# Stores of y and the next loads of x moved from SyncE's queue to ScalarE's

## The chip, the cores and the metric

One Trainium2 chip, all 8 cores. Each core works on one batch element of 4096 tokens and runs the same program; the cores exchange nothing. The metric is device time in microseconds of the slowest core; smaller is better.

## The reference

A decoder layer: a half-step SwiGLU feed-forward, a mixing block (causal pooling beside retention), a second half-step SwiGLU, a norm before each and one at the end.

```python
for l in range(DEPTH):                      # DEPTH = 1, D_MODEL = 1024, SEQ = 4096, BATCH = 8
    h = h + 0.5 * swiglu(rmsnorm(h, ffn1_norm[l]), ffn1_w1[l], ffn1_w3[l], ffn1_w2[l])   # D_FF = 2816
    u = rmsnorm(h, mix_norm[l])
    proj = u @ w_in[l]                      # pool input, q, k, v, g: 5 x 512 columns
    a = pool_mixer(u_pool, pool_w[l], pool_scale[l])
    b = retention(q, k, v, g, ret_norm[l])  # q and k rotated, chunks of 128 tokens
    h = h + jnp.concatenate([a, b], axis=-1) @ w_out[l]
    h = h + 0.5 * swiglu(rmsnorm(h, ffn2_norm[l]), ffn2_w1[l], ffn2_w3[l], ffn2_w2[l])
return rmsnorm(h, final_norm)
```

## The kernel before

A core cuts its 4096 tokens into 8 tiles of 512, and each tile into four row groups of 128 tokens. The tile's residual h (four row groups of 128 x 1024 f32, 512 KB each) lives in one of two buffers, `hbuf[ti % 2]`. x is loaded into it, every stage adds to it, and the final norm is written over it in place; from there it is stored to y. So the load of x for tile i + 2 (row group tt) must wait until the store of y of tile i (same tt) has landed; semaphore `o_sem` says so, `s_y` says that the final norm of a row group is done, `x_sem` that x has arrived.

The stages of different tiles are interleaved by hand. In the steady loop over i (0 to 6) they are: the projections of tile i (q and k for each of four chunks c, then v, then g, then the pool input; `projections`, lines 368 and 728), during which the first norm of tile i + 1 is computed and transposed; the gate and up matmuls of tile i + 1 (22 blocks, `gate_up`, L313), with retention pieces of tile i between them; `wout` (L543); the down projection of tile i + 1 (`down`, L324); gate and up of tile i's second feed-forward; its down projection, and then the final norm of tile i. The projections of tile i + 1 follow at once.

Each engine has a program of its own in the order of its text; it waits on semaphores. TensorE (PE) does the matmuls into eight PSUM banks. ScalarE (ACT) does sums of squares and square roots of the norms (`norm`, `final_norm`), silu, and the evictions of q, v, g and the pool input (`take_q`, `take_v`, ...), VectorE (DVE) the rest of the norms, the rotation of k and the additions to h, GpSimd (POOL) the rotation of q (`rope_q`) and, between the rotations, the DMAs that cast f32 weights. q of chunk c goes to PSUM bank 4 or 6; `take_q(c)` frees it, GpSimd rotates it, TensorE transposes it. TensorE's projection of chunk c + 2 waits for `take_q(c)`, its v projections of chunks 0 and 2 for `take_q(2)` and `take_q(3)` (L377, L392). `take_q(c)` itself waits for GpSimd's rotation of chunk c - 2.

The weights pass through a ring of 11 slots, one block of 128 x 2048 bf16 (512 KB) each. In its first uses a block is read as f32 and cast by a DMA that GpSimd issues (`ring<-wf`, L1170, queue q0); once it is written back to `scr` by SyncE (`scr<-ring`, L1254) and used again, SyncE loads it as bf16 (`ring<-scr`, L1259, queue q1). Tiles 0 to 3 still have many casts, tiles 5 to 7 none. A slot is refilled when TensorE has read it.

SyncE's program walks through the stream of blocks. At blocks 4, 6 and 8 of the projections of tile i (1 to 6) it also issues the four stores of tile i - 1 and the four loads of tile i + 1. In what follows y0 to y3 and x0 to x3 are these stores and loads by row group. Each waits in SyncE's program, and everything behind it waits too.

Of the kernel before, what the change touches and what calls it, by code (L numbers as in the profile page):

```python
# [14 lines left out]
T = 512  # L15
NTT = 4
# [7 lines left out]
NS = 11  # L24
# [3 lines left out]
def build_nc(ntiles=S // T):  # L28
# [22 lines left out]
    with es:  # L51
# [591 lines left out]
        def scalar_program(e):  # L643
# [40 lines left out]
            def silu(ti, ff, f):  # L684
                a = a_idx(ti, ff)
                e.wait_ge(s_pa, a * 2 * NF + 2 * f + 1)
                if a * NF + f >= 2:
                    e.wait_ge(s_act, a * NF + f - 1)
                e.activation(out=silu_t[f % 2][:], in_=psum[2 * (f % 2)][:], func=AF.Silu).then_inc(s_silu, 1)  # L689

            def take_q(ti, c):
                n = ti * 4 + c
                e.wait_ge(s_proj, ti * 20 + 2 * c + 1)
                if n >= 2:
                    e.wait_ge(s_rq, n - 1)
                e.activation(out=qs32[c % 2][:], in_=psum[4 + 2 * (c % 2)][:], func=AF.Copy).then_inc(s_ev, 1)  # L696
# [24 lines left out]
            def take_qkT(ti, c):  # L721
                e.wait_ge(s_qk, ti * 4 + c + 1)
                if c == 0 and ti > 0:
                    e.wait_ge(s_o, ti * 4)
                e.activation(out=qkT[:, c, :, :].rearrange("p a b -> p (a b)"),
                             in_=psum[2][:].bitcast(BF), func=AF.Copy).then_inc(s_qkT, 1)

            def projections(ti, nxt):
                take_q(ti, 0)
                take_q(ti, 1)  # L730
                take_q(ti, 2)
                take_qkT(ti, 0)
                take_q(ti, 3)
                if nxt:
                    norm1(ti + 1, 0)
                take_v(ti, 0)
                take_qkT(ti, 1)
                if nxt:
                    norm1(ti + 1, 1)
                take_v(ti, 1)  # L740
                take_v(ti, 2)
                take_qkT(ti, 2)
                if nxt:
                    norm1(ti + 1, 2)
                take_v(ti, 3)
                if nxt:
                    norm1(ti + 1, 3)
                take_g(ti, 0)
                take_qkT(ti, 3)
                take_g(ti, 1)  # L750
                take_g(ti, 2)
                if nxt:
                    evict_T(xnT, n1_idx(ti + 1), 0, 0)
                take_g(ti, 3)
                take_u(ti, 0)
                if nxt:
                    evict_T(xnT, n1_idx(ti + 1), 2, 0)
                take_u(ti, 1)
                take_u(ti, 2)
                take_u(ti, 3)  # L760
# [84 lines left out]
            for i in range(last):  # L845
                projections(i, True)
                for f in range(NF):
                    silu(i + 1, 0, f)
                    retention_piece(i, f)
                    if i == 0 and f in (14, 16):  # L850
                        g = f // 2 - 5
                        e.dma_start(out=gain_t[g][:], in_=gains[g].partition_broadcast(128)).then_inc(g_sem[g], 16)
                for tt in range(NTT):
                    norm2(i, tt)
                evict_T(xnT, n2_idx(i), 0, 0)
                evict_T(xnT, n2_idx(i), 2, 0)
                for tt in range(NTT):
                    norm_mix(i + 1, tt)
                if i == last - 1:
                    break  # L860
                for f in range(NF):
                    silu(i, 1, f)
                    if f == 2:
                        evict_T(xmT, nm_idx(i + 1), 0, 4)
                    if f == 4:
                        evict_T(xmT, nm_idx(i + 1), 2, 4)
                for tt in range(NTT):
                    final_norm(i, tt)
            for f in range(SPLIT):
                silu(last - 1, 1, f)  # L870
                if f == 2:
# [11 lines left out]
                final_norm(last - 1, tt)  # L883
            for f in range(NF):
                silu(last, 1, f)
            for tt in range(NTT):
                final_norm(last, tt)

        def vector_program(e):
            def norm(n, hb, tt, gi):  # L890
# [334 lines left out]

        def sync_program(e):
            def load_x(ti, tt):
                if ti >= 2:
                    e.wait_ge(o_sem[ti % 2][tt], 16 * (ti // 2))
                r0 = ti * T + tt * 128  # L1230
                e.dma_start(out=hbuf[ti % 2][:, tt, :], in_=x[r0:r0 + 128, :]).then_inc(x_sem[ti % 2][tt], 16)

            def store_y(ti, tt):
                r0 = ti * T + tt * 128
                e.wait_ge(s_y, ti * 4 + tt + 1)
                e.dma_start(out=y[r0:r0 + 128, :], in_=hbuf[ti % 2][:, tt, :]).then_inc(o_sem[ti % 2][tt], 16)

            def load_rope(ti):
                if ti >= 2:
# [8 lines left out]
            for n in range(len(stream)):  # L1248
                s = n % NS
                st, ti, k = stream[n]  # L1250
                m = n - LAG
                if m >= 0 and is_stored(m):
                    e.wait_ge(cast_sem[m % NS], 16 * n_cast[m])
                    e.dma_start(out=scr[blk_no[m]], in_=ring[m % NS][:]).then_inc(wb_sem[m % NS], 16)  # L1254
                if not is_cast(n):
                    free_slot(e, n)
                    m = store_n[blk_no[n]]
                    e.wait_ge(wb_sem[m % NS], 16 * n_store[m])
                    e.dma_start(out=ring[s][:], in_=scr[blk_no[n]]).then_inc(ring_sem[s], 16)  # L1259
                if n == 30:  # L1260
                    load_rope(0)
                    for tt in range(NTT):
                        load_x(1, tt)
                if (st, k) == ("b1", 0) and ti >= 1:
                    load_rope(ti)
                if (st, ti, k) == ("a2", last, NS + 2):
                    for tt in range(NTT):
                        store_y(last - 1, tt)
                if st == "in" and 1 <= ti < last:
                    if k == 4:  # L1270
                        store_y(ti - 1, 0)
                        load_x(ti + 1, 0)
                        store_y(ti - 1, 1)
                        load_x(ti + 1, 1)
                    if k == 6:
                        store_y(ti - 1, 2)
                        store_y(ti - 1, 3)
                    if k == 8:
                        load_x(ti + 1, 2)
                        load_x(ti + 1, 3)  # L1280
            for n in range(len(stream) - LAG, len(stream)):
                if is_stored(n):
                    e.wait_ge(cast_sem[n % NS], 16 * n_cast[n])
                    e.dma_start(out=scr[blk_no[n]], in_=ring[n % NS][:]).then_inc(wb_sem[n % NS], 16)
            for tt in range(NTT):
                store_y(last, tt)
            for s in range(NS):
                e.wait_ge(wb_sem[s], 16 * sum(1 for m in store_set if m % NS == s))
            for b in range(2):
# [100 lines left out]
```

## Time and profile before

| what | value |
|---|---|
| median of 3 runs | 2458.79 us (2456.19 to 2760.06) |
| profiled execution, its own time | 2461.0 us |
| span of its slowest core (core 1) | 2459.4 us |
| spans of the eight cores | 2435.4 to 2459.4 us |
| granted TensorE clock, core 1 | 0.984 |
| busy: PE, DVE, ACT, POOL | 96%, 33%, 32%, 14% |
| chain of waits: PE, DMA, DVE, issue | 87%, 9%, 2%, 2% |
| y<-h, issue to landing, median (32 transfers) | 8.6 us |
| h<-x, issue to landing, median (32 transfers) | 8.8 us |
| ring<-wf, issue to landing, median (280) | 16.4 us |

How to read it: busy time of PE says little, since matmuls are pipelined; the chain of waits says what ended last, and there the share of DMA is time in which the chain passes through a transfer. A timeline row is a start, a duration, the instruction, and in brackets the idle time of that engine before it with what ended it. The DMA rows give a queue's packets, its bytes, and the time that its packets took as a share of the 16 DMA engines over the window; the shares of two queues can add up to over 100%.

### The profile page before, as it was taken

How to read it: one execution, taken by the hardware profiler on the slowest of the kernel's cores; microseconds unless marked ns; L12 is line 12 of the kernel's file. 1: busy time of each engine (PE TensorE's matmuls, PEld its weight loads, DVE VectorE, ACT ScalarE, POOL GpSimd, SP SyncE). 2: the span in 40 equal slices, each digit the busy share in tenths (PEclk: the TensorE clock that was granted, in tenths of full speed). 3: DMA queues.
4: the chain of work that ended last, by engine and by line, in shares of the span. 5: the costliest groups of instructions: out<-in, count | busy, mean ns of one | idle time of the engine just before them, and what ended most of it. 6: DMA issues, size and time to landing. Idle time of an engine off the chain costs nothing.

```text
span 2459.4 us, 36080 instructions; the slowest of 8 cores (2435.4 to 2459.4 us)
## 1 busy us (share of the span) xinstructions
PE 2357.0 (96%) x12188; PEld 1118.4 (45%) x12188; DVE 805.0 (33%) x1301; ACT 794.4 (32%) x1521; POOL 349.1 (14%) x481
## 2 busy tenths in 40 slices
PE   6989999879999799998999999999999999999998
PEld 3345444334444344444444454444544444444443
DVE  2144321422323323234232342315332162352322
ACT  2136221252311442215322262214522155235221
POOL 2142111411112201123000220003000040030000
PEclk9999999989999899999999999999999999999999
DMA  9969999989799886988769765686445374454372
GB/s 205 168 109 185 191 150 168 160 192 177 136 179 185 218 177 132 205 176 248 182 137 225 183 204 152 163 204 221 139 125 172 116 236 146 130 156 139 112 223 86
DMA packets 119407, 418.74 MB, mean 170 GB/s; under 512 B 13760, under 2 KB 17984, under 8 KB 119232
## 3 DMA queue, kind: packets, MB, share of 16 engines
q0 software_dynamic: 41136, 147.38, 38.6%
q1 hardware_dynamic: 76800, 266.37, 34.2%
q10 hardware_dynamic: 1296, 2.69, 0.5%
q8 instruction: 106, 1.74, 0.3%
q14 instruction: 69, 0.57, 0.1%
HBM read 505.03 MB, written 58.72 MB: 229 GB/s over the span
## 4 chain that ended last, share of the span: by engine, by line
PE 87%; DMA 9%; DVE 2%; issue 2%; ACT 0%; SPq 0%; DVEq 0%; ACTq 0%; POOLq 0%
PE ps L313 48%; PE ps L324 23%; PE ps L336 7%; PE ps L543 4%; DMA y<-h 4%; DMA h<-x 2%; DMA ring<-wf 2%; PE ps L295 2%; DVE R L980 0%; PE ps L448 0%; DVE xnb L897 0%; DVE R L982 0%; PE ps L466 0%; PE ps L429 0%; PE ps L450 0%
## 5 line engine op out<-in xcount | busy, mean ns | idle before, releaser
L313 PE MATMUL ps<-xnT,ring 128*128 128x512 bf16 x5632 | 1242.3, 380 | 1.1 <-DVE xnT L926 1.1
L313 PEld LDWEIGHTS ps<-xnT,ring 128*128 128x128 bf16 x5632 | 547.6, 98 | 643.9 <-issue 5.2
L324 PE MATMUL ps<-ring,actT 128*128 128x512 bf16 x2816 | 624.6, 382 | 11.1 <-DMA ring<-wf 11.1
L934 DVE TENSOR_TENSOR actT<-silu,ps 128x512 bf16<-128x512 f32 x352 | 241.9, 687 | 977.1 <-PE ps L313 859.2
L324 PEld LDWEIGHTS ps<-ring,actT 128*128 128x128 bf16 x2816 | 276.0, 99 | 342.1 <-issue 23.7
L689 ACT ACTIVATE silu<-ps 128x512 f32<-128x512 f32 x352 | 210.7, 599 | 676.5 <-PE ps L313 667.3
L1170 POOL DMA_DIRECT2D ring<-wf x280 | 149.0, 538 | 1278.6 <-PE ps L313 750.8
L336 PE MATMUL ps<-ring,xmT 128*128 128x512 bf16 x1280 | 301.7, 388 | 13.3 <-DMA ring<-scr 13.1
L940 DVE SCALAR_TENSOR_TENSOR h<-ps,h 128x512 f32<-128x512 f32 x128 | 88.5, 691 | 455.6 <-PE ps L324 455.6
L649 ACT ACTIVATE xnb<-h 128x1024 bf16<-128x1024 f32 x96 | 101.8, 1061 | 344.9 <-DVE h L940 103.2
L336 PEld LDWEIGHTS ps<-ring,xmT 128*128 128x128 bf16 x1280 | 123.9, 100 | 150.5 <-issue 24.8
L897 DVE SCALAR_TENSOR_TENSOR xnb<-h,rstd,gain 128x1024 bf16<-128x1024 f32 x96 | 127.5, 1329 | 10.3
L672 ACT ACTIVATE junk<-h 128x1024 bf16<-128x1024 f32 x32 | 33.9, 1059 | 265.5 <-DVE h L940 205.8
L543 PE MATMUL ps<-ring,xmT 128*128 128x512 bf16 x512 | 111.8, 379 | 0.0
L1186 POOL TENSOR_TENSOR qsin<-qs,rope 128x256 f32<-128x256 f32 x32 | 31.6, 988 | 466.6 <-ACT qs L696 463.7
L295 PE MATMUL ps<-ident,xnb 128*128 128x128 bf16 x768 | 61.1, 225 | 27.1 <-DVE xnb L897 20.2
L543 PEld LDWEIGHTS ps<-ring,xmT 128*128 128x128 bf16 x512 | 50.1, 98 | 60.4
L295 PEld LDWEIGHTS ps<-ident,xnb 128*128 128x128 bf16 x768 | 52.3, 101 | 51.0 <-issue 32.1
L948 DVE TENSOR_TENSOR h<-ps,h 128x512 f32<-128x512 f32 x64 | 44.2, 690 | 49.7 <-PE ps L543 49.7
L1200 POOL TENSOR_TENSOR sgb<-sg,retg_b 128x512 bf16<-128x512 f32 x32 | 44.9, 1402 | 106.7 <-ACT sg L713 106.7
L680 ACT ACTIVATE xnT<-ps 128x1024 bf16<-128x1024 bf16 x32 | 32.8, 1025 | 80.3 <-PE ps L295 80.3
L689 ACT ACT_TABLE_LOAD x41 | 52.6, 1283 | 5.6 <-PE ps L313 4.9
(72 smaller groups left out, 1126.7 us busy)
## 6 DMA issues: line engine op xcount, KB each, us to landing
ring<-scr SPq DMA_DIRECT2D x360, 512.0 KB, 5.1
ring<-wf POOLq DMA_DIRECT2D x280, 512.0 KB, 16.4
scr<-ring SPq DMA_DIRECT2D x80, 512.0 KB, 9.7
h<-x SPq DMA_DIRECT2D x32, 512.0 KB, 8.8
y<-h SPq DMA_DIRECT2D x32, 512.0 KB, 8.6
gain<-gains ACTq DMA_DIRECT2D x4, 512.0 KB, 11.0
rope<-c_rope SPq DMA_DIRECT2D x8, 256.0 KB, 5.5
bands<-c_bands POOLq DMA_DIRECT2D x1, 384.0 KB, 23.2
```

The lines of the kernel that those rows point to most:

```text
L295: r = e.transpose(out=pbf[:, kc * 128:(kc + 1) * 128], in_=xnb[:, tt, kc * 128:(kc + 1) * 128], identity=ident[:])
L313: r = e.matmul(out=psum[2 * (f % 2) + half][:], lhsT=w[:, half, kc, :], rhs=xnT[:, kc, :], start=(kc == 0), stop=(kc == KC - 1))
L324: r = e.matmul(out=psum[4 + tt][:], lhsT=actT[:, f, tt * 128:(tt + 1) * 128], rhs=w[:, m % 4, :], start=(f == 0), stop=(f == NF - 1))
L336: r = e.matmul(out=psum[4 + j % 4][:], lhsT=xmT[:, kc, c * 128:(c + 1) * 128], rhs=w[:, kk, :], start=(kc == 0), stop=(kc == KC - 1))
L543: r = e.matmul(out=psum[4 + tt][:], lhsT=mixT[:, j, tt * 128:(tt + 1) * 128], rhs=w[:, j % 4, :], start=(j == 0), stop=(j == KC - 1))
L649: e.activation(out=xnb[:, tt, :], in_=hbuf[hb][:, tt, :], func=AF.Square, accum_out=ssq[:, tt:tt + 1]).then_inc(s_sq, 1)
L689: e.activation(out=silu_t[f % 2][:], in_=psum[2 * (f % 2)][:], func=AF.Silu).then_inc(s_silu, 1)
L897: e.scalar_tensor_tensor(out=xnb[:, tt, :], in0=hbuf[hb][:, tt, :], scalar=rstd[:, tt:tt + 1], in1=gain_t[gi][:], op0=ALU.mult, op1=ALU.mu ...
L934: e.tensor_tensor(out=actT[:, f, :], in0=silu_t[f % 2][:], in1=psum[2 * (f % 2) + 1][:], op=ALU.mult).then_inc(s_act, 1)
L940: e.scalar_tensor_tensor(out=hbuf[hb][:, tt, dh * 512:(dh + 1) * 512], in0=psum[4 + tt][:], scalar=0.5, in1=hbuf[hb][:, tt, dh * 512:(dh + ...
L1170: e.dma_start(out=ring[m % NS][:], in_=wf[blk_no[m]]).then_inc(cast_sem[m % NS], 16)
L1200: e.tensor_tensor(out=sgb[:, c, :], in0=sg32[:], in1=retg_b[:], op=ALU.mult).then_inc(s_sgb, 1)
```

## The change

The eight transfers of each tile go to ScalarE's program. `store_y` and `load_x` with their waits become ScalarE functions. After the second, third and fourth `final_norm` of tile i it issues y0, y1, y2 of that tile, and x0 between y1 and the fourth `final_norm`. In `projections` it issues x1 and y3 behind the first eviction of q, x2 behind the second, and x3 behind the transposed q and k of chunk 0. The stores of tile 6 go behind the third silu of the last gate stage, those of the last tile between and behind its final norms. The initial loads of x stay on SyncE.

```diff
             def projections(ti, nxt):
+                moves = 1 <= ti < last
                 take_q(ti, 0)
+                if moves:
+                    load_x(ti + 1, 1)
+                    store_y(ti - 1, 3)
                 take_q(ti, 1)
+                if moves:
+                    load_x(ti + 1, 2)
                 take_q(ti, 2)
                 take_qkT(ti, 0)
+                if moves:
+                    load_x(ti + 1, 3)
                 take_q(ti, 3)
...
-                for tt in range(NTT):
-                    final_norm(i, tt)
+                final_norm(i, 0)
+                final_norm(i, 1)
+                store_y(i, 0)
+                final_norm(i, 2)
+                store_y(i, 1)
+                load_x(i + 2, 0)
+                final_norm(i, 3)
+                store_y(i, 2)
...
             for f in range(NF):
                 silu(last, 1, f)
+                if f == 2:
+                    for tt in range(NTT):
+                        store_y(last - 1, tt)
             for tt in range(NTT):
                 final_norm(last, tt)
+                if tt >= 1:
+                    store_y(last, tt - 1)
+            store_y(last, 3)
...
-                if st == "in" and 1 <= ti < last:
-                    if k == 4:
-                        store_y(ti - 1, 0)
-                        load_x(ti + 1, 0)
-                        store_y(ti - 1, 1)
-                        load_x(ti + 1, 1)
-                    if k == 6:
-                        store_y(ti - 1, 2)
-                        store_y(ti - 1, 3)
-                    if k == 8:
-                        load_x(ti + 1, 2)
-                        load_x(ti + 1, 3)
```

ScalarE, at the step from tile 0 to tile 1: from the second final norm of tile 0 to the fourth eviction of q of tile 1, before (L672 and L675 are a final norm's sum of squares and root, L696 an eviction of q, L725 that of the transposed q and k):

```order
L672 ACTIVATE junk,ssq<-h 128x1024 [waits s_h]
L675 ACTIVATE rt<-ssq,eps_t 128x1 [waits s_fsq]
L672 ACTIVATE junk,ssq<-h 128x1024 [waits s_h]
L675 ACTIVATE rt<-ssq,eps_t 128x1 [waits s_fsq]
L672 ACTIVATE junk,ssq<-h 128x1024 [waits s_h]
L675 ACTIVATE rt<-ssq,eps_t 128x1 [waits s_fsq]
L696 ACTIVATE qs<-ps 128x512 [waits s_proj,s_rq] x3
L725 ACTIVATE qkT<-ps 128x1024 [waits s_qk,s_o]
L696 ACTIVATE qs<-ps 128x512 [waits s_proj,s_rq]
```

The same stretch in the changed kernel, from behind the second final norm (L694 is `store_y`, L699 `load_x`, L706 the eviction of q; o0_0 to o0_3 say that a store has landed):

```order
L694 DMA y<-h 128x1024 [waits s_y]
L672 ACTIVATE junk,ssq<-h 128x1024 [waits s_h]
L675 ACTIVATE rt<-ssq,eps_t 128x1 [waits s_fsq]
L694 DMA y<-h 128x1024 [waits s_y]
L699 DMA h<-x 128x1024 [waits o0_0]
L672 ACTIVATE junk,ssq<-h 128x1024 [waits s_h]
L675 ACTIVATE rt<-ssq,eps_t 128x1 [waits s_fsq]
L694 DMA y<-h 128x1024 [waits s_y]
L706 ACTIVATE qs<-ps 128x512 [waits s_proj,s_rq]
L699 DMA h<-x 128x1024 [waits o0_1]
L694 DMA y<-h 128x1024 [waits s_y]
```

and on from there, without a gap:

```order
L706 ACTIVATE qs<-ps 128x512 [waits s_proj,s_rq]
L699 DMA h<-x 128x1024 [waits o0_2]
L706 ACTIVATE qs<-ps 128x512 [waits s_proj,s_rq]
L735 ACTIVATE qkT<-ps 128x1024 [waits s_qk,s_o]
L699 DMA h<-x 128x1024 [waits o0_3]
L706 ACTIVATE qs<-ps 128x512 [waits s_proj,s_rq]
```

Three of the four evictions of q now stand behind a load that waits for a landed store.

SyncE one tile later, during the projections of tile 2 (stores of tile 1, loads of tile 3), before:

```order
L1259 DMA ring<-scr 128x2048 [waits s_pb,wb9,wb6]
L1254 DMA scr<-ring 128x2048 [waits cast6]
L1236 DMA y<-h 128x1024 [waits s_y]
L1231 DMA h<-x 128x1024 [waits o1_0]
L1236 DMA y<-h 128x1024 [waits s_y]
L1231 DMA h<-x 128x1024 [waits o1_1]
L1236 DMA y<-h 128x1024 [waits s_y] x2
L1259 DMA ring<-scr 128x2048 [waits s_pb,wb2,wb10]
L1254 DMA scr<-ring 128x2048 [waits cast10]
L1231 DMA h<-x 128x1024 [waits o1_2]
L1231 DMA h<-x 128x1024 [waits o1_3]
L1259 DMA ring<-scr 128x2048 [waits s_pb,wb10]
```

and in the changed kernel (L1277 writes a block back, L1282 loads one):

```order
L1282 DMA ring<-scr 128x2048 [waits s_pb,wb9,wb6]
L1277 DMA scr<-ring 128x2048 [waits cast6]
L1282 DMA ring<-scr 128x2048 [waits s_pb,wb2,wb10]
L1277 DMA scr<-ring 128x2048 [waits cast10]
L1282 DMA ring<-scr 128x2048 [waits s_pb,wb10]
L1282 DMA ring<-scr 128x2048 [waits s_proj,wb6,wb3]
```

The weight blocks that stood behind the waits for y and x now wait only for their own slots and write-backs.

## Rows read from the trace of the kernel before

**Rows 1.** Chain of waits, stages 1 to 3: start us, us, what

```profile
447.59 10.05 DMA y<-h
...
475.08 14.74 DMA y<-h
489.88 14.17 DMA h<-x
...
775.55 8.72 DMA y<-h
...
806.53 17.07 DMA h<-x
...
1087.32 7.04 DMA y<-h
...
1118.32 9.25 DMA h<-x
```

**Rows 2.** Windows of stages 1 and 4: length, busy us (count), PEclk, DMA, GB/s

```profile
454.60:522.20 67.60, 42.17 (x241) 20.85 (x240) 29.66 (x47) 24.62 (x49) 29.54 (x35) 0.82 0.91 197
...
1397.80:1439.00 41.20, 39.51 (x242) 19.95 (x241) 32.14 (x47) 24.19 (x49) 26.86 (x25) 1.00 0.94 288
```

**Rows 3.** Timeline of PE, first gate matmuls behind stages 1 to 4

```profile
522.22 3.62 PE L313 MATMUL ps<-xnT,ring 128*128 128x512 bf16 x16
...
842.28 3.62 PE L313 MATMUL ps<-xnT,ring 128*128 128x512 bf16 x16
...
1145.81 3.62 PE L313 MATMUL ps<-xnT,ring 128*128 128x512 bf16 x16
...
1438.97 3.62 PE L313 MATMUL ps<-xnT,ring 128*128 128x512 bf16 x16
```

**Rows 4.** Timeline of ACT in stage 4: start us, us, instruction, idle before

```profile
1411.68 0.60 ACT L696 ACTIVATE qs<-ps 128x512 f32<-128x512 f32 x1 [1.69 <-POOL qrot L1192]
...
1420.45 1.11 ACT L649 ACTIVATE xnb<-h 128x1024 bf16<-128x1024 f32 x1
```

**Rows 5.** DMA queues, y0's issue to x2's landing, stages 1, 2, 3

```profile
q0 software_dynamic: 1799, 6.52, 78.0%
q1 hardware_dynamic: 1262, 4.62, 24.6%
...
q0 software_dynamic: 1239, 4.49, 60.3%
q1 hardware_dynamic: 1540, 5.65, 37.4%
...
q1 hardware_dynamic: 1666, 6.09, 52.0%
q0 software_dynamic: 687, 2.49, 39.9%
```

**Rows 6.** Timeline of POOL: casts behind its rotations of q, stages 1 to 3

```profile
473.27 1.67 POOL L1170 DMA_DIRECT2D ring<-wf  x3
...
479.72 1.14 POOL L1170 DMA_DIRECT2D ring<-wf  x2
...
800.95 1.14 POOL L1170 DMA_DIRECT2D ring<-wf  x2
...
806.69 0.60 POOL L1170 DMA_DIRECT2D ring<-wf  x1
...
1112.90 0.60 POOL L1170 DMA_DIRECT2D ring<-wf  x1
```

**Rows 7.** Timeline of SP in stage 4 and in the last gate stage

```profile
1391.21 0.34 SPq L1236 DMA_DIRECT2D y<-h  x1
...
1403.97 1.50 SPq L1236 DMA_DIRECT2D y<-h  x2
...
1413.96 1.84 SPq L1231 DMA_DIRECT2D h<-x  x2
...
2349.12 2.99 SPq L1236 DMA_DIRECT2D y<-h  x4
```

More of the change, by code:

```diff
@@ L689, in silu, with store_y, load_x @@
                 e.activation(out=silu_t[f % 2][:], in_=psum[2 * (f % 2)][:], func=AF.Silu).then_inc(s_silu, 1)
+            def store_y(ti, tt):
+                r0 = ti * T + tt * 128
+                e.wait_ge(s_y, ti * 4 + tt + 1)
+                e.dma_start(out=y[r0:r0 + 128, :], in_=hbuf[ti % 2][:, tt, :]).then_inc(o_sem[ti % 2][tt], 16)
+            def load_x(ti, tt):
+                e.wait_ge(o_sem[ti % 2][tt], 16 * (ti // 2))
+                r0 = ti * T + tt * 128
+                e.dma_start(out=hbuf[ti % 2][:, tt, :], in_=x[r0:r0 + 128, :]).then_inc(x_sem[ti % 2][tt], 16)
             def take_q(ti, c):
@@ L1227, in load_x @@
             def load_x(ti, tt):
-                if ti >= 2:
-                    e.wait_ge(o_sem[ti % 2][tt], 16 * (ti // 2))
                 r0 = ti * T + tt * 128
                 e.dma_start(out=hbuf[ti % 2][:, tt, :], in_=x[r0:r0 + 128, :]).then_inc(x_sem[ti % 2][tt], 16)
[L1233 to L1236, printed above, removed]
             def load_rope(ti):
@@ L1265, in sync_program @@
                     load_rope(ti)
-                if (st, ti, k) == ("a2", last, NS + 2):
-                    for tt in range(NTT):
-                        store_y(last - 1, tt)
-                if st == "in" and 1 <= ti < last:
-                    if k == 4:
-                        store_y(ti - 1, 0)
-                        load_x(ti + 1, 0)
-                        store_y(ti - 1, 1)
-                        load_x(ti + 1, 1)
-                    if k == 6:
-                        store_y(ti - 1, 2)
-                        store_y(ti - 1, 3)
-                    if k == 8:
-                        load_x(ti + 1, 2)
-                        load_x(ti + 1, 3)
             for n in range(len(stream) - LAG, len(stream)):
@@ L1284, in sync_program @@
                     e.dma_start(out=scr[blk_no[n]], in_=ring[n % NS][:]).then_inc(wb_sem[n % NS], 16)
-            for tt in range(NTT):
-                store_y(last, tt)
             for s in range(NS):
```

## The prediction

> **What bounds the kernel now.** TensorE is busy in 96% of the span, so an edit elsewhere pays only where TensorE stands still. I read the chain of waits first, because it names what ended late. Apart from matmuls it holds one long family: y<-h and h<-x, transfers of the output and of the next input, and they cluster in the projection stages of tiles 1, 2 and 3 (I call these stages 1 to 3) [rows 1]. In stage 1 the first store, y0, takes 10.05 us; y1 leaves only behind it and x0; y2 waits until 475.08; and the loads x2 and x3 start at 489.88 and the first lands 14.17 us later. In stages 2 and 3 the last pair of loads starts at 806.53 and 1118.32, and takes 17.07 and 9.25 us. So the two loads on which rows 2 and 3 of the next tile's first norm wait land 56.5, 48.1 and 40.3 us after y0's issue. The cause is the order: on SyncE's queue a load waits until its store has landed, and the store behind that load waits too.
>
> Next, the stage lengths by window: 67.6 us for stage 1 against 41.2 us for the projection stage of tile 4 (stage 4), which does the same work [rows 2]. By the first matmul of the following gate stage, which ends each of them [rows 3], stages 1, 2, 3 last 67.6, 59.8 and 51.5 us. The excess over stage 4 is 26.4 + 18.6 + 10.3 = 55.3 us, 2.2% of the time. That is all the change can win. Stages 5 and 6 look like stage 4.
>
> The ScalarE timeline of stage 4 gives the two undisturbed distances that I need [rows 4]: from the fourth eviction of q (1411.68) to the stage's end (1438.97) 27.3 us, and from the norm of row 2 (1420.45) to it 18.5 us. Stage 2 before is 806.53 + 17.07 + 18.5 = 842.1, which is where it ends (842.28). So x2's landing sets these stages and nothing else does.
>
> Last, what the DMA engines did between y0's issue and that landing [rows 5]. Shares of the 16 engines: 78.0 + 24.6%, 60.3 + 37.4% and 39.9 + 52.0%. In stages 1 and 2 they are full. A cast-and-load of one weight block (0.524 MB on q0) costs 0.780 x 56.5 / (6.52 / 0.524) = 3.5 us of all engines, in stages 2 and 3 3.4. A plain transfer on q1 costs 0.246 x 56.5 / (4.62 / 0.524) = 1.6 us, in stages 2 and 3 1.7 and 1.8. In units: stage 1 had 12.4 casts and 8.8 plain transfers before the landing, stage 2 8.6 and 10.8, stage 3 4.7 and 11.6.
>
> **The change, part by part.** It takes 24 stores and 24 loads (six stages) and the eight last stores off SyncE's queue, and puts each, with its wait, between ScalarE's instructions.
>
> *The new gate.* ScalarE may not evict q(1) before y1 has landed (x1 is issued there), q(2) not before y2, q(3) not before y3. TensorE and GpSimd's rotation of q wait for these evictions. A new stage therefore ends at y3's landing + 27.3 us, and, since TensorE comes back from a stall at the lower of its clocks (granted 0.82 of full speed over stage 1, 1.00 over stage 4 [rows 2]), I add 2 us: 29.3 us. This trades a shorter queue ahead (six transfers y0, y1, x0, y2, x1, y3 instead of eight) for 27.3 - 18.5 = 8.8 us more work behind it. x2 needs to land only 8.8 us after y3, x3 11 us after, and both are issued by then: they are not late.
>
> *When y3 lands.* Nothing shows this queue, so I count engine work. Nearest rows below: all of it as now. The casts that GpSimd issues after its third and fourth rotations of q (five at 473.27 and 479.72 in stage 1, two at 800.95 and one at 806.69 in stage 2, one in stage 3 [rows 6]) fall behind, because those rotations now wait for the late evictions. That leaves 7.4, 5.6 and 3.7 casts. Of the plain transfers six are x and y; one more in stage 1, three to five in stage 2 and four in stage 3 are weight blocks and write-backs, which SyncE, free now, issues earlier. Work: 7.4 x 3.55 + 7 x 1.6 = 37 us, over 102.6% full = 36.4. Stage 2: 5.6 x 3.4 + 10 x 1.67 = 35.7. Stage 3: 3.7 x 3.4 + 10 x 1.8 = 31 at full engines, 32 taken.
>
> Stage 1: 447.6 + 36.4 + 29.3 = 513.3 against 522.2: **-8.9 us**. Stage 2: 775.6 + 35.7 + 29.3 = 840.6 against 842.3: **-1.7**. Stage 3: 1087.3 + 32 + 29.3 = 1148.6 against 1145.8: **+2.8**.
>
> The Trainium skill (DMA: Bandwidth & Descriptors, Queues, rings and completion order) says each DMA engine takes turns between the queues that have work, a packet at a time, and ScalarE's queue is one of its own. By that the stores would get a turn per cast packet. But y0, alone on its queue, took 10.05 us [rows 1] where one cast and one transfer of work are 5.1, so I do not build the sum on it; it returns among the rivals.
>
> *Stages 4 to 6.* Here nothing waits for x now, and the gate can only cost. y2 and y3, issued at 1403.97 [rows 7], had landed when the two loads behind them went out (from 1413.96). In the changed order they no longer stand behind x0, a weight block and a write-back, and leave 2 to 3 us sooner; y3 should land by 1410 to 1412, and q(3) was evicted at 1411.68. What is left is y2's issue ahead of the eviction of q(0): 0.34 us if the issue is free [rows 7], up to 1.5 us for a pair under load. GpSimd's four rotations run back to back behind that eviction, so it is not hidden. I take **+1 us each, +3**; bounds 0 and +4 each.
>
> *The rest costs nothing.* The other issues stand where ScalarE idles anyway: it is busy 24 of 41 us in stage 4 [rows 2]. The wait of x0 (y0 landed) holds the fourth sum of squares back by some 2 us in stage 1, which only delays y2, counted above. The four stores of tile 6 move to the third gate block of the last tile; a group of four took 2.99 us on SyncE [rows 7], less than one gate block (16 matmuls) of TensorE, 3.62 us [rows 3]: under 0.5 us once. The final stores still leave when their rows are ready. SyncE's queue is freed of its waits; the weight blocks behind them come sooner, but TensorE's waits for them lay inside stages that x2 ended.
>
> **Sum.** -8.9 - 1.7 + 2.8 + 3 = -4.8 us on the profiled execution's own 2461.0 us (span 2459.4): 2456.2. That execution is 0.1% above the median of 2458.79, so a median is 2 us lower at best; I take **2455 us**.
>
> **Rivals.**
>
> *The queue moves as before.* Eight transfers took 56.5, 48.1 and 40.3 us; six at that pace take 42.4, 36.1 and 30.2. The stages then change by -2.9, -1.3 and +1.0, with +3 behind: 2461. If the weight blocks that SyncE now issues early come ahead of y3 on top (four of 1.7 us in stages 2 and 3) and stages 4 to 6 lose 3 us each, it is 2461 + 13.6 + 6 = 2481. For it: nothing gives the engines more capacity. Against: the five casts of stage 1 surely go later. By the Trainium skill (same page, Issuing engines are not separate DMA queues) a second issuing engine saves only the sequencer's time, and that would make this the outcome; the trace agrees on capacity (engines full), but what is changed here is also the order.
>
> *A turn of its own.* If y and x alternate with casts, six transfers pass behind at most six casts: 6 x (3.55 + 1.6) = 30.9 us in stage 1, 5.5 less than I take; in stages 2 and 3 there are fewer than six casts, so nothing changes: 2450. This is the rule of the Trainium skill named above. Against: y0's 10.05 us.
>
> *The stall goes.* If y3 landed about 20 us after y0 everywhere, as in stage 4, nearly all of the 55.3 us would go (50 by the terms above): 2461 - 50 + 3 = 2414, which with a few us more is faster by over 2%. For it only that y2 and y3 are issued up to 14 us sooner. Against: 26 us of casts alone lie ahead in stage 1. With landings at 31, 28 and 25 us it is 2436; that is my low end.
>
> *ScalarE pays for every store (the other side).* With L from y0's issue to y3's landing, stages 1 to 3 change by L - 45.3, L - 37.4 and L - 29.2, and each of stages 4 to 6 by L - 18.5 once L is over 20.5. The sum passes +49 us (2%) at L = 36 in all six: 2510. For it: an evicting engine that waits on a memory write has no other work, and q(2), q(3) hold TensorE, GpSimd and the casts behind them. Against: in stage 4 L was 22.8 at most even with the waits between the stores [rows 7].
>
> That the change does not do what it says is excluded by the order: the transfers stand on ScalarE with their waits.
>
> **How the numbers follow.** My forecast 0.56, the pace as before 0.23, a turn of its own 0.10, the stall goes 0.04, ScalarE pays 0.07. What a measurement here can tell from no change is about 2%, 49 us. The first three are all within it: faster 0.04, same 0.89, slower 0.07. The range takes in the bounds of the first three: 2434 to 2481.
>
> **What would show it.** Right: in stages 1 to 3 ScalarE's idle time moves from the norms of rows 1 and 2 to the evictions of q(2) and q(3), ended by y<-h; y3 lands 36, 36 and 32 us after y0; GpSimd's casts of stage 1 leave after 480; stage 1 shrinks to about 59 to 60 us, stages 2 and 3 hardly change; stages 4 to 6 stay at 41 to 42 us. Wrong: stages 4 to 6 over 45 us (ScalarE pays), or stage 1 under 50 us (the landing was not bound by engine work), or a wait for weight blocks that appears in the following gate stage because the casts came late.

## The result

| | kernel before | changed kernel |
|---|---|---|
| median, 12 runs each | 2458.84 us | 2467.41 us |
| ratio of the runs, 95% interval | 1 | 1.0035 (1.0021 to 1.0049) |
| profiled execution, span of its slowest core | 2461.0, 2459.4 us | 2462.8, 2460.9 us |
| mean span of the eight cores, profiled execution | 2449.6 us | 2452.4 us |

About one execution in three of the changed kernel and some of the kernel before had one die at a lower granted clock and took longer; the medians in this document count every execution, ratios and their intervals leave these out, and no profile is of one.

By the ratio the change costs 0.35%, 8.6 us. That is clear of noise and of the other sign than my 2455 us.

The chain of waits by engine and by line is nearly what it was. The share of DMA is 9% as before: the wait for transfers did not fall.

```profile
PE 86%; DMA 9%; issue 2%; DVE 2%; ACT 1%; POOL 1%; ACTq 0%; DVEq 0%; SPq 0%; POOLq 0%
PE ps L313 47%; PE ps L324 24%; PE ps L336 6%; PE ps L543 4%; DMA y<-h 4%; DMA ring<-wf 4%; PE ps L295 2%; DMA h<-x 1%; ACT xnb L649 0%; PE ps L448 0%; ACT junk L672 0%; DVE R L1010 0%; DVE h L950 0%; PE ps L363 0%; ACT v_tok L713 0%
```

In the sections on queues, q10, ScalarE's queue, has 32 MB where it had 2.7; y<-h takes 9.0 us (median, from issue to landing) instead of 8.6, h<-x of ScalarE 10.9 instead of 8.8, and SyncE's weight loads are quicker (4.4 instead of 5.1).

```profile
q1 hardware_dynamic: 68736, 237.01, 28.3%
q10 hardware_dynamic: 9360, 32.06, 3.9%
...
ring<-scr SPq DMA_DIRECT2D x360, 512.0 KB, 4.4
...
y<-h ACTq DMA_DIRECT2D x32, 512.0 KB, 9.0
h<-x ACTq DMA_DIRECT2D x24, 512.0 KB, 10.9
```

The chain of waits in order of time (start us, us, what) shows where they now stand:

```profile
448.94 10.35 DMA y<-h
463.08 26.26 DMA y<-h
...
780.22 22.81 DMA y<-h
...
1086.40 19.37 DMA y<-h
...
1389.48 15.71 DMA y<-h
...
1985.70 13.80 DMA y<-h
```

Two things have moved against [rows 1]. In stages 1 to 3 it is no longer the loads x2 and x3 that stand in the chain, but y3 (26.3, 22.8 and 19.4 us from issue to landing). And there are new entries, 1389.48 and 1985.70, in stages 4 and 6, where the kernel before had none. ScalarE's timeline says why (start us, us, instruction, idle time before it and what ended it); first stage 1, then stage 4, both of the changed kernel:

```profile
478.53 0.35 ACTq L699 DMA_DIRECT2D h<-x  x1
479.04 0.60 ACT L706 ACTIVATE qs<-ps 128x512 f32<-128x512 f32 x1 [14.86 <-DMA y<-h]
...
489.41 0.35 ACTq L699 DMA_DIRECT2D h<-x  x1
489.92 0.60 ACT L706 ACTIVATE qs<-ps 128x512 f32<-128x512 f32 x1 [9.37 <-DMA y<-h]
...
1399.82 0.35 ACTq L699 DMA_DIRECT2D h<-x  x1
1400.33 0.60 ACT L706 ACTIVATE qs<-ps 128x512 f32<-128x512 f32 x1 [9.22 <-DMA y<-h]
...
1405.26 0.35 ACTq L699 DMA_DIRECT2D h<-x  x1
1405.76 0.60 ACT L706 ACTIVATE qs<-ps 128x512 f32<-128x512 f32 x1 [3.92 <-PE ps L336]
```

In each pair the eviction of q(2), then that of q(3), leaves 0.5 us after the load in front of it, and that load leaves when y2 or y3 has landed. In stage 4 of the kernel before, q(2) is evicted 9.0 us after the stage's start and q(3) 13.9 us after it. Here that would be 1394.0 and 1398.9, and they came at 1400.33 and 1405.76. (The trace puts q(3)'s own wait down to TensorE, but the load ahead of it left only at y3's landing.) TensorE's windows of stages 4 and 6 (columns as in [rows 2]) are 47.2 and 45.6 us long against 41.2, at a granted clock of 0.96:

```profile
1385.00:1432.20 47.20, 41.29 (x242) 20.59 (x241) 31.56 (x47) 24.02 (x49) 24.96 (x25) 0.96 0.76 245
...
1981.20:2026.80 45.60, 41.15 (x241) 20.67 (x240) 32.33 (x47) 24.23 (x49) 24.36 (x24) 0.96 0.66 232
```

A table by stage says where the time went: from the first projection matmul to the first gate matmul behind it, mean of the eight cores of the profiled execution.

| stage | 1 | 2 | 3 | 4 | 5 | 6 |
|---|---|---|---|---|---|---|
| before, us | 64.2 | 57.2 | 50.1 | 41.1 | 41.1 | 41.0 |
| changed, us | 57.6 | 55.7 | 51.2 | 46.7 | 44.1 | 43.5 |
| difference | -6.6 | -1.5 | +1.1 | +5.6 | +3.0 | +2.5 |
| forecast | -8.9 | -1.7 | +2.8 | +1 | +1 | +1 |
| y3 landed after y0's issue, changed | 36.4 | 34.9 | 30.5 | 25.8 | 24.2 | 23.7 |
| forecast | 36.4 | 35.7 | 32 | 19 to 21 | | |
| y3 landed after y0's issue, before | 42.4 | 35.0 | 29.7 | 23.4 | 19.7 | 21.0 |

The stretches between the stages are the same within 0.5 us (251.8 to 257.7 us). Stages 1 to 3 gave 7.0 us, stages 4 to 6 took 11.1: +4.1 on the mean core. On the profiled slowest core stages 4 to 6 alone took 6.1, 3.9 and 4.6 us. The table says where the time goes, and not how much in all: the profiled execution of the changed kernel was one of its shorter ones (2462.8 us), that of the kernel before took 2461.0 us, and these two are only 1.8 us apart where the ratio over all runs gives 8.6. Where the rest lies no profile shows.

The last row matters for what follows. In the kernel before y3 landed 23.4, 19.7 and 21.0 us after y0 in stages 4 to 6, and only a load waited for it. The fourth eviction of q is due 20.5 us after y0's issue ([rows 4] and [rows 7]: 1411.68 - 1391.21). In the changed kernel it waits for this landing, so whatever is over 20.5 us is lost. Nor did y3 leave much sooner: 11.1, 11.4 and 11.5 us after y0, against 12.3, 11.6 and 11.6 before.

So the question was the 11 us of stages 4 to 6. (The expectations below number their theories each for itself; here they have these numbers.) Theory 1, crowding behind a gate: ScalarE's evictions wait for y2 and y3, and these land late because SyncE, freed of its waits, sends the weight blocks of the next stage at the same time. Theory 2: the six transfers delay each other whatever SyncE does. Theory 3: ScalarE's issuing costs the time. The DMA queues of stage 6 from y0's issue to y3's landing (packets, MB, share of 16 engines; then issues), before:

```profile
q1 hardware_dynamic: 1334, 4.90, 75.5%
...
ring<-scr SPq DMA_DIRECT2D x4, 512.0 KB, 9.6
```

and changed:

```profile
q1 hardware_dynamic: 922, 3.38, 44.4%
q10 hardware_dynamic: 960, 3.53, 37.7%
...
ring<-scr SPq DMA_DIRECT2D x10, 512.0 KB, 10.3
```

(The first is of core 1, the second of core 6.) In 22 us before, 4 weight blocks of q1 were issued; in 25 us now 10, and the share of q1, now without y and x (44.4%), is above that of y and x (37.7%). On the mean of the cores 9, 10 and 10 weight blocks are issued between y0 and x3 in stages 4 to 6, against 3, 4 and 4 before. SyncE's timeline shows what held them back before: behind the two blocks of 1989.19 it waited for the landings of y2 and y3, sent x2 and x3, and then eight blocks at once.

```profile
1989.19 0.97 SPq L1259 DMA_DIRECT2D ring<-scr  x2
1998.12 1.34 SPq L1231 DMA_DIRECT2D h<-x  x2
1999.62 8.31 SPq L1259 DMA_DIRECT2D ring<-scr  x8
```

### The profile page after: what moved, and what is told of

It is laid out like the page before. It is cut to its first block, busy times and chain, and to the rows that moved or that the text cites. A ratio compares the mean times of both kernels' runs of the same rounds, so it can differ in the third digit from the quotient of the medians.

```text
span 2460.9 us, 36080 instructions; the slowest of 8 cores (2443.9 to 2460.9 us)
## 1 busy us (share of the span) xinstructions
PE 2357.6 (96%) x12188; PEld 1117.9 (45%) x12188; DVE 805.4 (33%) x1301; ACT 791.5 (32%) x1521; POOL 343.4 (14%) x481
## 3 DMA queue, kind: packets, MB, share of 16 engines
q0 software_dynamic: 41136, 147.38, 36.4%
## 4 chain that ended last, share of the span: by engine, by line
PE 86%; DMA 9%; issue 2%; DVE 2%; ACT 1%; POOL 1%; ACTq 0%; DVEq 0%; SPq 0%; POOLq 0%
PE ps L313 47%; PE ps L324 24%; PE ps L336 6%; PE ps L543 4%; DMA y<-h 4%; DMA ring<-wf 4%; PE ps L295 2%; DMA h<-x 1%; ACT xnb L649 0%; PE ps L448 0%; ACT junk L672 0%; DVE R L1010 0%; DVE h L950 0%; PE ps L363 0%; ACT v_tok L713 0%
## 5 line engine op out<-in xcount | busy, mean ns | idle before, releaser
L324 PE MATMUL ps<-ring,actT 128*128 128x512 bf16 x2816 | 624.0, 382 | 10.7 <-DMA ring<-wf 10.7
L336 PE MATMUL ps<-ring,xmT 128*128 128x512 bf16 x1280 | 303.3, 389 | 11.5 <-ACT qs L706 11.3
L672 ACT ACTIVATE junk<-h 128x1024 bf16<-128x1024 f32 x32 | 33.8, 1057 | 266.6 <-DVE h L970 200.8
L1216 POOL TENSOR_TENSOR qsin<-qs,rope 128x256 f32<-128x256 f32 x32 | 26.2, 819 | 503.9 <-ACT qs L706 502.2
L295 PE MATMUL ps<-ident,xnb 128*128 128x128 bf16 x768 | 60.4, 223 | 27.3 <-DVE xnb L927 20.1
L543 PEld LDWEIGHTS ps<-ring,xmT 128*128 128x128 bf16 x512 | 50.1, 98 | 60.5
L978 DVE TENSOR_TENSOR h<-ps,h 128x512 f32<-128x512 f32 x64 | 44.1, 689 | 49.7 <-PE ps L543 49.7
L706 ACT ACTIVATE qs<-ps 128x512 f32<-128x512 f32 x32 | 19.1, 597 | 126.2 <-DMA y<-h 59.9
L1230 POOL TENSOR_TENSOR sgb<-sg,retg_b 128x512 bf16<-128x512 f32 x32 | 45.2, 1412 | 70.3 <-ACT sg L723 69.2
## 6 DMA issues: line engine op xcount, KB each, us to landing
h<-x ACTq DMA_DIRECT2D x24, 512.0 KB, 10.9
```

Of the source, the lines that this page charges most:

```text
L295: r = e.transpose(out=pbf[:, kc * 128:(kc + 1) * 128], in_=xnb[:, tt, kc * 128:(kc + 1) * 128], identity=ident[:])
L324: r = e.matmul(out=psum[4 + tt][:], lhsT=actT[:, f, tt * 128:(tt + 1) * 128], rhs=w[:, m % 4, :], start=(f == 0), stop=(f == NF - 1))
L336: r = e.matmul(out=psum[4 + j % 4][:], lhsT=xmT[:, kc, c * 128:(c + 1) * 128], rhs=w[:, kk, :], start=(kc == 0), stop=(kc == KC - 1))
L543: r = e.matmul(out=psum[4 + tt][:], lhsT=mixT[:, j, tt * 128:(tt + 1) * 128], rhs=w[:, j % 4, :], start=(j == 0), stop=(j == KC - 1))
L1230: e.tensor_tensor(out=sgb[:, c, :], in0=sg32[:], in1=retg_b[:], op=ALU.mult).then_inc(s_sgb, 1)
```

## Experiments

Lengths of stages are means of the eight cores of a profiled execution. The kernel before ran on the same chip as each group; ratios are to it.

### Stores on ScalarE, loads on SyncE

```diff
 scalar, after the final norms and in projections:
                 store_y(i, 1)
-                load_x(i + 2, 0)
...
                 take_q(ti, 0)
                 if moves:
-                    load_x(ti + 1, 1)
                     store_y(ti - 1, 3)
                 take_q(ti, 1)
-                if moves:
-                    load_x(ti + 1, 2)
                 take_q(ti, 2)
                 take_qkT(ti, 0)
-                if moves:
-                    load_x(ti + 1, 3)
                 take_q(ti, 3)
 sync, with the wait for o_sem back in load_x:
+                    if k == 4:
+                        load_x(ti + 1, 0)
+                        load_x(ti + 1, 1)
+                    if k == 8:
+                        load_x(ti + 1, 2)
+                        load_x(ti + 1, 3)
```

> Only the stores of y stay on ScalarE; the loads of x, with their waits for the landed stores, are back on SyncE at their old places, so ScalarE waits for no landing. If the waits for landings ahead of q(1), q(2), q(3) are what stages 4 to 6 lose (theory 1), these stages return to 41.1 us, and stages 1 to 3 keep the early stores but end at x2's landing + 18.5 us instead of y3's landing + 27.3: about 54, 47 and 44 us (from 64, 57 and 50 on the mean core of the kernel before). Time about 2430 us. If ScalarE's issuing itself is what costs (theory 2, 0.35 us and a gap per store), stages 4 to 6 stay at 44 to 47 us and the time stays near 2455 or above.

Measured: 2440.55 us, ratio 0.9916 (0.9893 to 0.994). Stages 50.0, 48.9, 47.2, 41.1, 41.1, 41.0 us. Run again beside another kernel:

> The kernel with stores on ScalarE and loads on SyncE again, beside the next one on the same chip: about 2440 us, ratio 0.990 to 0.994 to the kernel before.

Measured: 2441.92 us, ratio 0.9913 (0.9898 to 0.9927); stages 52.7, 50.7, 47.3, 41.1, 41.1, 41.0.

Theory 3 (the expectation calls it theory 2) falls: with four stores per stage issued from ScalarE stages 4 to 6 are what they were before to 0.1 us. What costs is the wait for a landing on ScalarE, not the issue. y3 itself landed 20.6, 20.4 and 20.1 us after y0 in stages 4 to 6. ScalarE and SyncE in stage 1 of this kernel:

```profile
447.50 0.35 ACTq L694 DMA_DIRECT2D y<-h  x1
...
458.82 0.36 ACTq L694 DMA_DIRECT2D y<-h  x1
...
478.34 1.06 ACT L649 ACTIVATE xnb<-h 128x1024 bf16<-128x1024 f32 x1 [3.67 <-DMA h<-x]
...
487.03 1.06 ACT L649 ACTIVATE xnb<-h 128x1024 bf16<-128x1024 f32 x1 [4.17 <-DMA h<-x]
...
457.24 2.14 SPq L1255 DMA_DIRECT2D h<-x  x2
...
472.30 6.13 SPq L1255 DMA_DIRECT2D h<-x  x2
```

The stores leave in time (y0 to y3 within 11.3 us, before within 24.2), the loads wait for them on SyncE, and ScalarE waits only for x itself, 2 to 4 us at each norm instead of 12 and 14. Stages 1 to 3 come to 146.1 us where I had expected 145, and the profiled execution took 2431.6 us, as expected. But three others took 2440 to 2442, and in the second profile (2441.9 us) the same stages come to 150.7. The time of this kernel varies by 10 us, in part with its stages 1 and 2, and one profile shows one case of it.

### The changed kernel, SyncE still making its old waits

```diff
 sync, no transfer issued:
+                if st == "in" and 1 <= ti < last:
+                    if k == 4:
+                        landed(0)      # wait_ge on o_sem of row group 0
+                        landed(1)
+                    if k == 6:
+                        e.wait_ge(s_y, (ti - 1) * 4 + 4)
+                    if k == 8:
+                        landed(2)
+                        landed(3)
```

> The changed kernel, with SyncE still making its old waits for y and x at their old places (it issues none of these transfers), so weight blocks are held back as before. If y2 and y3 land late in stages 4 to 6 because nine or ten weight blocks now share the engines with them, against four before (crowding), the landings fall from 12 to 16 us to under 10, the stages to about 42.5 us, and the time to about 2458 us. If the six transfers of y and x delay each other whatever SyncE does, stages 4 to 6 stay at 44 to 47 us and the time at 2467 us.

Measured: 2456.09 us, ratio 0.9984 (0.9974 to 0.9995), against 1.0035 of the changed kernel. Adding waits made it 0.5% faster. Stages 56.1, 52.7, 50.3, 45.1, 41.8, 41.5. The same queues in stage 6 of this kernel (core 6), y0's issue to y3's landing:

```profile
q10 hardware_dynamic: 997, 3.63, 42.1%
q1 hardware_dynamic: 575, 2.10, 26.8%
...
ring<-scr SPq DMA_DIRECT2D x4, 512.0 KB, 7.7
```

Between y0 and x3 there are again 3, 4 and 4 weight blocks, y3 lands 24.8, 22.0 and 21.7 us after y0 (from 25.8, 24.2, 23.7), and stages 4 to 6 lose 5.2 us in all instead of 11.1. So crowding by early weight blocks (theory 1) is about half of their loss. Stages 1 to 3 gained by the same edit, 5.4 us in all. The blocks are not held back quite as before: the first behind y0 leaves 7.6 to 7.8 us after it in stages 4 to 6, against 10.0, 9.0 and 9.3 in the kernel before.

Of what is left stage 4 has 4.0 us; stages 5 and 6 have 0.7 and 0.5. Stage 4's is no new delay. It is the only one of the three with a cast in it, y3 landed late there in the kernel before too (23.4 us), and 24.8 - 20.5 = 4.3 us is what the new wait costs by the landing alone. Whether theory 2 has a part in the 0.7 to 2.3 us by which y3 still lands later than before was not separated: these loads and the first block both leave at other times than before.

### The changed form in stages 1 to 3 only

```diff
-                moves = 1 <= ti < last
+                moves = 1 <= ti < last and ti <= 3
```

(and the same condition for the stores behind the final norms; SyncE issues the rest as before).

> The changed form in stages 1 to 3, the form before in stages 4 to 6. If the parts add up, stages 4 to 6 are 41.1 us again, stages 1 to 3 keep their mean gain of 6.6 and 1.5 us and loss of 1.1 us, and the time is about 2453 us. If the gain of stages 1 to 3 is not there on the slowest cores, it is 2458 us or more.

Measured: 2455.79 us, ratio 0.9986 (0.9974 to 0.9998). Stages 58.5, 57.1, 50.9, 41.1, 41.1, 41.0. The parts add up within 2 us (stages 1 to 3 gave 5.0 us here, 7.0 in the changed kernel): without stages 4 to 6 the changed form is a small gain, and what makes it a loss lies in these three.

### Loads behind the evictions of q, with and without SyncE's waits

```diff
                 take_q(ti, 0)
                 if moves:
-                    load_x(ti + 1, 1)
                     store_y(ti - 1, 3)
                 take_q(ti, 1)
-                if moves:
-                    load_x(ti + 1, 2)
                 take_q(ti, 2)
                 take_qkT(ti, 0)
-                if moves:
-                    load_x(ti + 1, 3)
                 take_q(ti, 3)
+                if moves:
+                    for tt in range(1, NTT):
+                        load_x(ti + 1, tt)
```

> All on ScalarE, but x1, x2, x3 are issued behind the fourth eviction of q, so no eviction of q waits for a landing. By theory 1 q(2) and q(3) are on time; stages 1 to 3 end at x2's landing + 18.5 us, about 54, 48 and 45 us; in stages 4 to 6 x1, issued at +14 us, lands 1 to 3 us late for its norm, stages of 42 to 44 us. Time about 2438 us. By theory 2 stages 4 to 6 stay at 44 to 47 us.

Measured: 2470.62 us, ratio 1.0037 (1.0025 to 1.0049). Stages 58.8, 56.3, 49.9, 44.7, 44.1, 44.8. My expectation missed: q is evicted on time, and nothing is won. Stages 4 to 6 came out as the expectation's other theory had them, but the first experiment leaves nothing to the cost of issuing. ScalarE in stage 4:

```profile
1400.73 0.60 ACT L706 ACTIVATE qs<-ps 128x512 f32<-128x512 f32 x1 [1.68 <-POOL qrot L1220]
1400.80 4.80 ACTq L699 DMA_DIRECT2D h<-x  x3
1405.82 1.06 ACT L649 ACTIVATE xnb<-h 128x1024 bf16<-128x1024 f32 x1 [4.49 <-DMA y<-h]
```

The three loads (4.80 us from the first to the last) still wait for y3's landing, now ahead of the first norm, and x1 to x3 leave together and late. The gate was moved, not removed; the loads pay for it.

The same kernel with the waits of SyncE of the second experiment (its diff of sync, added to this one):

> Both edits at once: x1, x2, x3 issued behind the fourth eviction of q, and SyncE making its old waits at their old places. Each alone left stages 4 to 6 at 44.5 us (loads behind q) and 42.8 us (SyncE waits) on the mean. If crowding by early weight blocks makes y land late, and late landings do harm through either place of the loads, the two together give 41 to 42 us, and stages 1 to 3 about 52, 50 and 48 us: time near 2440 us. If ScalarE's own issuing costs something, stages 4 to 6 stay above 42.5 us.

Measured: 2460.22 us, ratio 0.9999 (0.999 to 1.0008). Stages 58.7, 56.3, 47.3, 42.7, 44.6, 45.4. The expectation missed: stages 1 and 2 are 58.7 and 56.3 us where I had 52 and 50, and only stage 4 came near the expected 41 to 42. In stages 5 and 6 there were 8.5 and 9.2 weight blocks between y0 and x3 again, since SyncE's waits (for landed stores) end before ScalarE, which first evicts q(3), sends the loads. ScalarE in stage 6:

```profile
1994.52 1.57 ACTq L699 DMA_DIRECT2D h<-x  x3
1996.30 1.06 ACT L649 ACTIVATE xnb<-h 128x1024 bf16<-128x1024 f32 x1 [1.25 <-issue]
...
2003.94 1.06 ACT L649 ACTIVATE xnb<-h 128x1024 bf16<-128x1024 f32 x1 [4.16 <-DMA h<-x]
```

x1, sent at 1994.5, arrives for its norm at 2003.9, after a wait of 4.16 us. Holding back weight blocks helps only while the transfers that they would crowd are already out.

### Casts behind the first gate product

```diff
                     rope_q(i, c)
-                    if c == 2:
-                        cast_upto(place[("in", i, 4)] + NS)
-                cast_upto(place[("in", i, 6)] + NS)
...
                 for c in range(NTT):
                     gate(i, c)
+                    if c == 0:
+                        cast_upto(place[("in", i, 6)] + NS)
```

(for i of 1 and more), in the kernel before:

> The kernel before, with one edit on GpSimd: the casts that it issues behind the third and fourth rotation of q go behind its first gate product (about 12 us before the stage's end). If x2's landing is bound by the work of the DMA engines, taking five, three and one cast of 3.5 us out from ahead of it shortens stages 1 to 3 by up to 17, 10 and 3 us, to about 50, 47 and 47 us: about 2430 us. If the landing is bound by the order of waits on SyncE alone, the stages stay at 64, 57 and 50 us. If the casts come too late, the gaps between stages grow above 251.8 us by what TensorE waits for weight blocks.

Measured: 2438.86 us, ratio 0.9914 (0.9894 to 0.9934). Stages 52.5, 47.9, 45.9, 41.1, 41.1, 41.0: 11.7, 9.3 and 4.2 us less for five, three and one casts out of the way. The gaps behind the stages are unchanged within 0.2 us. The last two are near the work of the engines that the sum counted with (10 and 3 us); the first is two thirds of its 17. If only the order of waits on SyncE counted, nothing would have changed; so the landings of stages 1 to 3 hang on the work ahead of them. GpSimd and SyncE in stage 1 (core 6): the five casts leave at 496.59 instead of 473 to 480, and x2 leaves 33.9 us after y0, where in the kernel before it left after 42.3 us on the core of [rows 1] and after 40.8 on this core.

```profile
496.59 2.91 POOL L1170 DMA_DIRECT2D ring<-wf  x5
...
474.73 1.24 SPq L1238 DMA_DIRECT2D y<-h  x2
...
482.62 2.00 SPq L1233 DMA_DIRECT2D h<-x  x2
```

With stores on ScalarE and loads on SyncE (the first experiment's diff and this one together):

> Stores on ScalarE, loads on SyncE (2440.6 us so far), with the same edit on GpSimd. By engine work stages 1 to 3 fall from 50, 49 and 47 us to about 44 us each: about 2427 us. If the casts are then late, the gaps behind the stages grow and nothing is gained.

Only one execution counts, 2430.5 us (stages 51.1, 47.1, 44.4), too few for a verdict. The same kernel again:

> Stores on ScalarE, loads on SyncE, late casts, whose only undisturbed execution took 2430.5 us (stages 1 to 3: 51.1, 47.1, 44.4 us against 50.0, 48.9, 47.2 without the late casts). If engine work still binds, the late casts take another 3 us off, 2430 to 2437 us. If with early stores the casts no longer stand ahead of the loads that matter, it is the same as the stores alone within 3 us.

Measured: 2434.62 us, ratio 0.9885 (0.9869 to 0.9901), beside 0.9913 (0.9898 to 0.9927) for the stores alone on the same chip. Stages 51.9, 46.9, 44.4, 41.1, 41.1, 41.0. The two edits overlap: 0.9% each, 1.15% together, since both shorten the same three stages. In stage 1 the five late casts are worth 11.7 us in the kernel before and only 0.8 us here (52.7 to 51.9); why was not looked into. This is the fastest kernel of the study.

### Half the bytes

```diff
-                e.dma_start(out=y[r0:r0 + 128, :], in_=hbuf[ti % 2][:, tt, :]).then_inc(o_sem[ti % 2][tt], 16)
+                e.dma_start(out=y[r0:r0 + 128, 0:512], in_=hbuf[ti % 2][:, tt, 0:512]).then_inc(o_sem[ti % 2][tt], 16)
```

(and ScalarE's loads of x alike; this kernel leaves out half of y and half of x.)

> The changed kernel with every store of y and every load of x that ScalarE issues cut to its first 512 columns, half the bytes; half of y is not written and half of x is stale. If the landings are bound by the work of the engines, y3 comes about 5 us earlier in each stage (half of six transfers of 1.6 to 1.8 us), stages 1 to 3 fall from 57.6, 55.7 and 51.2 us to about 53, 51 and 46 us, and stages 4 to 6 from 46.7, 44.1 and 43.5 to 42 or less: about 2440 us. If landings are a fixed latency or a fixed number of turns, the stages stay as they are.

Measured: 2450.53 us, ratio 0.9956 (0.9938 to 0.9974). Stages 53.9, 54.2, 48.7, 44.5, 41.3, 41.3; y3 landed 33.0, 33.7, 27.7, 24.1, 21.5 and 21.4 us after y0. The landings do depend on bytes, so they are no fixed latency, but halving them brought y3 forward by 1.2 to 3.4 us and not by 5. In stages 5 and 6 it was enough: with y3 at about 21.5 us the gate costs 0.2 to 0.3 us. What else fills the time in stage 4 (24.1 us with half the bytes) was not separated; it holds a cast and two write-backs.

## Why the prediction was wrong

**Which step failed.** "Stages 4 to 6 ... I take +1 us each, +3; bounds 0 and +4 each." They cost 5.6, 3.0 and 2.5 us on the mean core, and 14.6 us in all on the slowest. The mechanism had been named (ScalarE must wait for y3's landing ahead of q(3), free below 20.5 us after y0), and the size of its input was wrong: I let y3 land by 1410 to 1412, 19 to 21 us after y0, since its issue came earlier. It landed 25.8, 24.2 and 23.7 us after y0. Over the prediction's threshold of 20.5 us that is 5.3, 3.7 and 3.2 us, 12.2 together against 11.1 measured. The further 2 us per stage for the lower clock, which make its rule L - 18.5, were not lost here.

**Why the input was wrong: the landing before.** That "in stage 4 L was 22.8 at most" is not what [rows 7] say. The pair of loads that starts at 1413.96 is x2, behind y2's landing, and x3, behind y3's, and takes 1.84 us. y3 took 10.7 us from its issue and landed at 1415.4, 24.2 us after y0 (mean of the cores 23.4), and not by 1413.96. I then took 2 to 3 us off for an earlier issue, where it came only 1.2, 0.2 and 0.1 us earlier. By the same count even the old landings (23.4, 19.7, 21.0), put behind the new wait, would cost 2.9, 0 and 0.5 us.

**Why it was wrong: the crowd.** "The rest costs nothing ... the weight blocks behind them come sooner". I had priced SyncE's freedom at nothing by asking whether TensorE waits for these blocks. I should have asked what they share with y and x. In stages 1 to 3 the sum did count one to five early blocks and write-backs ahead of y3, in stages 4 to 6 none, where in fact six more blocks are issued by x3. With SyncE's waits restored, and nothing else changed, the loss of stages 4 to 6 fell from 11.1 to 5.2 us, stages 1 to 3 gained another 5.4, and the time went from ratio 1.0035 to 0.9984.

**Stages 1 to 3 held.** -8.9, -1.7, +2.8 forecast; -6.6, -1.5, +1.1 measured on the mean core. y3's landing, counted from engine work, was 36.4, 35.7 and 32 us against 36.4, 34.9 and 30.5. That engine work binds there is borne out by the late casts in the kernel before (11.7, 9.3, 4.2 us), in stage 1 for two thirds of it. The 29.3 us from y3's landing to the end was 1 to 1.6 us too long (57.6 + 7.0 - 36.4 = 28.2 in stage 1).

**The issue of the stores was free**, shown by 41.1 us in stages 4 to 6 with stores alone on ScalarE. The prediction gave it 0.34 to 1.5 us per stage ahead of q(0): too much.

**The rivals.** "ScalarE pays for every store" was right in kind: the evicting engine that waits on a memory write is the loss, at L of 24 to 26 us instead of the 36 it needed for 2%. "The queue moves as before" gave 2461 to 2481. The measured time is in it, and the 3 us in each of stages 4 to 6 of its upper part are near what happened; but its 42.4 us for y3 in stage 1 (36.4 measured) and its 13.6 us for early blocks in stages 2 and 3 (-1.5 and +1.1) are not, so that the time agrees is in part luck.

*A turn of its own* did not give its 2450 us: y3 landed after 36.4 us in stage 1, where it had 30.9. The turns themselves are in the trace. Of the changed kernel, four microseconds of stage 6, from 1994.3 on (core 6, 20 us after y0's issue), and four of stage 1, from 470.9 on (core 1, 22 us after it), with casts on the other queue:

```profile
q10 hardware_dynamic: 228, 0.82, 50.3%
q1 hardware_dynamic: 222, 0.80, 50.2%
...
q0 software_dynamic: 133, 0.48, 67.7%
q10 hardware_dynamic: 133, 0.48, 34.7%
```

With both queues at work each moves as many packets as the other. That is the rule of the Trainium skill (DMA: Bandwidth & Descriptors, Queues, rings and completion order) that the prediction cites, and the trace agrees with it. Two things in the trace say why it did not bring y3 forward as the rival had it. A turn is only every other packet: with weight blocks queued throughout, q1 takes the rest, 44.4% of the engines beside 37.7% for y and x in stage 6. And a transfer's packets do not move at once. In the 4 us after y0's issue in stage 1 only casts moved, in the changed kernel (core 6, from 448.94 to 452.9) as in the kernel before (core 1, from 447.59 to 451.5):

```profile
q0 software_dynamic: 158, 0.58, 104.6%
...
q0 software_dynamic: 167, 0.62, 106.4%
```

So y0's 10.05 us, which the prediction held against the turn, is in good part time ahead of its first packet, and did not speak against it. A queue of its own gave y and x half; SyncE's waits had kept the others away.

**What would have shown it.** Stages 1 to 3 showed the signs that I had listed. In stages 4 to 6 the sign of being wrong, "over 45 us", is there in stage 4 (46.7) and on the slowest core in stage 6 (45.6); the others stand at 43.5 to 45.0, between it and "41 to 42".

**What stays open.** How much of y3's lateness with SyncE's waits in place (24.8, 22.0 and 21.7 us, before 23.4, 19.7 and 21.0) is theory 2; why half the bytes brought y3 forward by only 1.2 to 3.4 us; and the part of the 8.6 us that the profiled pair does not show.

## What to carry to other kernels

A wait in a transfer queue is also a priority: it holds back everything behind it. Before a transfer is taken off such a queue, count what will be issued into its time, and price it by the engine time that it takes from the transfers someone waits for. Before a computing engine is made to wait for a landing, read when that landing comes now, by its own row and not by its neighbour's: one that costs nothing today, because only a load waits for it, may already be too late. Put on a computing engine only transfers whose condition is met when it gets there (a store one norm behind its own, 0.35 us and hidden here), and leave those that wait for a landing to a queue that computes nothing: this split, half of the change, gained 0.9% where the whole of it lost 0.35%. And look for work that can leave later: nine casts (five, three and one) moved behind the loads that someone waits for gained as much.

## What the runs showed of the hardware

- ScalarE issues a 512 KB store in 0.34 to 0.35 us, and 0.5 us pass from the issue to the eviction behind it; beside its idle time that cost nothing (stages of 41.1 us with and without).
- While the engines are full, y3 of stage 1 took 26.3 us from issue to landing, where such a store takes 2.6 us at least; a cast (1 MB read, 0.5 MB written) takes the 16 engines 3.4 to 3.5 us and a plain 512 KB transfer 1.6 to 1.8 us [rows 5], and counting these gave the landings to within 1.5 us.
- Two queues at work together moved equally many packets: 228 and 222 (weight blocks) in 4 us, 133 and 133 (casts) in another 4, where the casts' packets took 67.7% of the engines and those of y and x 34.7%.
- A store issued behind a backlog of casts moved no packet in its first 4 us.
